# A decoder layer with 128 experts: the shared expert's work spread over 54 instead of 26 of the 64 expert pairs

### What does this kernel compute?

```python
D_MODEL = 1024; N_EXPERTS = 128; TOP_K = 8; D_EXPERT = 256; D_SHARED = 256; ROUTED_SCALE = 2.5

def moe_ffn(x, prm):
    xt = x.reshape(n_tok, D)
    scores = jax.nn.sigmoid(xt @ prm['w_router'])
    _, idx = lax.top_k(scores + prm['b_router'], TOP_K)
    ...
    # for each chosen (token, expert): h = silu(xb @ w_e1[e]) * (xb @ w_e3[e]);  acc[tok] += (h @ w_e2[e]) * gate
    routed = ...
    shared = (jax.nn.silu(xt @ prm['w_s1']) * (xt @ prm['w_s3'])) @ prm['w_s2']
    return shared + routed

# in the layer:
y = layer_norm(ALPHA * h + moe_ffn(h, prm), prm['ln2_g'], prm['ln2_b'], LN_EPS)
```

### What was edited?

The four late groups of the first layer move to the even pairs 4, 12, 20 and 28, and the second layer's five tiles to the pairs 36, 37, 40, 41 and so on up to 52, 53. The condition around both holds up to pair 53 instead of 25. On TensorE the common condition `i > 7` ahead of the tiles' conditions is gone, with the two waits now inside tile 0. On VectorE and ScalarE the work goes by one condition for each group or tile, with fixed addresses instead of computed ones.

```diff
+LATE_AT, BASE_AT = (1, 3, 5, 7), 9
 ... TensorE
-                    with pe.If((NP // 2) * r + i < 13):
+                    with pe.If((NP // 2) * r + i < 2 * (BASE_AT + NTT)):
                         if v == 0:
                             for g in range(4):
-                                with pe.If(i < 4 + g):
-                                    with pe.If(i > 2 + g):
+                                with pe.If(i < 2 * LATE_AT[g] + 1):
+                                    with pe.If(i > 2 * LATE_AT[g] - 1):
                                         shared_late(g)
-                        with pe.If(i > 7):
-                            pe.wait_ge(sem("shared_down_loaded"), 16)
-                            pe.wait_ge(s_base, 17)
-                            for t in range(NTT):
-                                with pe.If(i < 9 + t):
-                                    with pe.If(i > 7 + t):
-                                        (shared_rows if t < SUMMED else base)(t, v)
+                        for t in range(NTT):
+                            with pe.If(i < 2 * (BASE_AT + t) + 1):
+                                with pe.If(i > 2 * (BASE_AT + t) - 1):
+                                    if t == 0:
+                                        pe.wait_ge(sem("shared_down_loaded"), 16)
+                                        pe.wait_ge(s_base, 17)
+                                    (shared_rows if t < SUMMED else base)(t, v)
 ... ScalarE
-                    if u in (0, 2):
-                        with act.If((NP // 4) * r + i < 4 - u // 2):
-                            with act.If(i > 1 - u // 2):
-                                act.wait_ge(s_sh, 2 * i + u // 2)
-                                act.activation(ssil[:, 0, :], m.ps[7][:, 0:THIRD], ACT.Silu).then_inc(s_ss, 1)
+                    if u == 0:
+                        with act.If((NP // 4) * r + i < LATE_AT[3] + 1):
+                            for g in range(4):
+                                with act.If(i < LATE_AT[g] + 1):
+                                    with act.If(i > LATE_AT[g] - 1):
+                                        act.wait_ge(s_sh, 3 + g)
+                                        act.activation(ssil[:, 0, :], m.ps[7][:, 0:THIRD], ACT.Silu).then_inc(s_ss, 1)
 ... VectorE
-                    with dve.If((NP // 4) * r + i < (7 if u < 2 else 6)):
-                        if u == 0:
-                            with dve.If(i < 4):
-                                with dve.If(i > 1):
-                                    dve.wait_ge(s_ss, 2 * i)
 ...
+                    if u < 2:
+                        with dve.If((NP // 4) * r + i < BASE_AT + NTT):
+                            if u == 0:
+                                for g in range(4):
+                                    with dve.If(i < LATE_AT[g] + 1):
+                                        with dve.If(i > LATE_AT[g] - 1):
+                                            j, x = (0, 2) if g == 0 else (1, g - 1)
+                                            dve.wait_ge(s_ss, 3 + g)
+                                            dve.tensor_tensor(sact[:, j, third(x)], m.ps[7][:, THIRD:2 * THIRD], ssil[:, 0, :],
+                                                              ALU.mult).then_inc(s_sa, 1)
+                                            if g == 3:
+                                                shared_samples()
+                            for x in range(SUMMED, NTT):
+                                with dve.If(i < BASE_AT + x + 1):
+                                    with dve.If(i > BASE_AT + x - 1):
+                                        dve.wait_ge(s_bp, 17 + 2 * x + u)
+                                        dve.wait_ge(s_res, 16 * NTT - 16)
+                                        rows = res[:, x, 512 * u:512 * u + 512]
+                                        dve.scalar_tensor_tensor(out=rows, in0=rows, scalar=ALPHA, in1=m.ps[7][:, :],
+                                                                 op0=ALU.mult, op1=ALU.add).then_inc(s_base, 1)
```

More of the change, by code:

```diff
@@ L2243, in scalar @@
                     act.activation(yg[:, u % 2, 512:D], p_y[:, :], ACT.Copy, scale=found[:, u, 2:3]).then_inc(s_ya, 1)
-                    if u in (0, 2):
-                        with act.If((NP // 4) * r + i < 4 - u // 2):
-                            with act.If(i > 1 - u // 2):
-                                act.wait_ge(s_sh, 2 * i + u // 2)
-                                act.activation(ssil[:, 0, :], m.ps[7][:, 0:THIRD], ACT.Silu).then_inc(s_ss, 1)
+                    if u == 0:
[5 more added lines that the diff above has]
+                                        act.activation(ssil[:, 0, :], m.ps[7][:, 0:THIRD], ACT.Silu).then_inc(s_ss, 1)
                     if u == 2:
-                        with act.If((NP // 4) * r + i < 4):
-                            with act.If(i > 2):
+                        with act.If((NP // 4) * r + i < LATE_AT[3] + 1):
+                            with act.If(i > LATE_AT[3] - 1):
                                 act.wait_ge(s_sa, 6)
```

### Where does the old version spend its time?

The page is one execution under the profiler, slowest core; times in us unless marked ns, Lnnn a source line. Parts: engine busy times, 40 slices in busy tenths (PEclk is TensorE's granted clock), DMA queues, the critical chain, the costliest instruction groups (busy, mean ns, idle before and its releaser), DMA issues.

```text
span 1918.9 us, 34467 instructions
## 1 busy us (share of the span) xinstructions
PE 1854.2 (97%) x12982; PEld 1200.2 (63%) x12982; DVE 621.4 (32%) x1561; ACT 400.3 (21%) x928; POOL 365.7 (19%) x529
## 2 busy tenths in 40 slices
PE   7999999999999999999999999999999999999997
PEld 6857777888888885565556555555555555555552
DVE  1296765784224312621211222212121111111113
ACT  0114455552220101311111111111111111111113
POOL 1000000888883000011111111111111111111110
PEclk8999999999999999999999999999999999999999
DMA  4443222011244325389999999999999999999996
GB/s 121 145 134 119 91 67 50 3 36 37 69 151 111 112 79 197 156 340 420 416 394 373 409 420 407 383 385 420 421 420 420 421 421 421 420 421 420 420 415 241
DMA packets 162071, 523.14 MB, mean 273 GB/s; under 512 B 23157, under 2 KB 90023, under 8 KB 111685
## 3 DMA queue, kind: packets, MB, share of 16 engines
q1 hardware_dynamic: 139737, 482.05, 64.4%
q0 software_dynamic: 20640, 37.04, 5.3%
q10 hardware_dynamic: 1620, 3.05, 0.5%
HBM read 517.80 MB, written 41.42 MB: 291 GB/s over the span
## 4 chain that ended last, share of the span: by engine, by line
PE 75%; DMA 18%; DVE 2%; issue 1%; ACT 1%; DVEq 1%; SPq 0%; ACTq 0%; POOLq 0%
PE bank L2111 17%; DMA arena<-in_w_e 16%; PE bank L1460 9%; PE bank L2137 8%; PE bank L522 5%; PE bank L1467 5%; PE bank L558 4%; PE bank L1218 4%; PE bank L2022 4%; PE bank L1956 3%; PE bank L2053 3%; PE bank L2046 2%; PE bank L1982 2%; PE bank L547 1%; PE bank L2124 1%
## 5 line engine op out<-in xcount | busy, mean ns | idle before, releaser
L2111 PE MATMUL bank<-arena 128*64 128x256 f32 x4096 | 458.7, 380 | 18.6 <-DMA arena<-in_w_e 16.4
L2111 PEld LDWEIGHTS bank<-arena 128*64 128x64 f32 x4096 | 294.1, 137 | 197.0 <-issue 38.6
L2137 PE MATMUL bank<-arena 128*64 128x512 f32 x1024 | 247.9, 605 | 0.0
L2422 DVE TENSOR_TENSOR arena<-bank,arena 128x256 f32<-128x256 f32 x64 | 27.2, 425 | 553.7 <-ACT arena L2239 553.7
L1460 PE MATMUL bank<-arena 128*128 128x276 f32 x768 | 182.6, 396 | 0.0
L1926 POOL DMA_INDIRECT arena<-h_rows,index x66 | 66.9, 1013 | 563.2 <-PE bank L2053 504.1
L2137 PEld LDWEIGHTS bank<-arena 128*64 128x64 f32 x1024 | 62.1, 136 | 170.2 <-issue 73.1
L1460 PEld LDWEIGHTS bank<-arena 128*128 128x128 f32 x768 | 145.7, 190 | 32.3
L2022 PE MATMUL bank<-arena 128*128 128x512 f32 x264 | 141.5, 619 | 0.9 <-ACT arena L2243 0.9
L1942 POOL DMA_INDIRECT routed_rows<-arena,index x64 | 64.6, 1009 | 379.8 <-ACT arena L2243 371.5
L1218 PE MATMUL bank<-arena 64*64 64x64 f32 (+2 forms) x2816 | 118.4, 238 | 11.7 <-DVE arena L1324 3.9
(11 more groups left out here) (351 smaller groups left out, 1958.1 us busy)
## 6 DMA issues: line engine op xcount, KB each, us to landing
arena<-in_w_e SPq DMA_DIRECT2D x384, 1024.0 KB
arena<-in_w_in SPq DMA_DIRECT2D x50, 512.0 KB, 4.2
arena<-routed_rows SPq DMA_DIRECT2D x7, 1024.0 KB, 20.5
arena<-routed_rows SPq DMA_DIRECT2D x12, 512.0 KB, 12.4
arena<-in_w_mem_kv SPq DMA_DIRECT2D x4, 1024.0 KB, 5.9
arena<-in_cache_mem_k SPq DMA_DIRECT2D x8, 512.0 KB, 4.7
arena<-in_cache_mem_v SPq DMA_DIRECT2D x8, 512.0 KB, 5.6
arena<-in_w_out SPq DMA_DIRECT2D x2, 2048.0 KB, 12.3
```

The source lines that it names most:

```text
L2111: mm = pe.matmul(p_gu[t * S:(t + 1) * S, x * DE:(x + 1) * DE], xt[:, v, c, t * S:(t + 1) * S], w13[2 * v + t][:, x, c, :], start=(c == 0), ...
L2137: mm = pe.matmul(p_y[t * S:(t + 1) * S, :], hidT[:, j, t * S:(t + 1) * S], w2[2 * v + t][:, j, h * 512:(h + 1) * 512], start=(j == 0), sto ...
```

### How fast was the old version?

| | |
|---|---|
| time, median of 3 runs (lowest, highest) | 1916.72 us (1915.35, 1919.9) |
| the profiled execution: span | 1918.9 us |
| TensorE matmul busy | 1854.2 us, 97% |
| VectorE, ScalarE, GpSimd busy | 621.4, 400.3, 365.7 us |
| DMA | 523.14 MB, mean 273 GB/s |
| chain that ended last | PE 75%, DMA 18% (arena<-in_w_e 16%) |
| expert pairs in the span | from 826.8 us to about 1874 us |

### What was predicted before the run?

TensorE, with exposed tests, was to bound the first 54 pairs instead of the weight loads. Gaps +45, earlier gaps -5 and weight waits -21 gave +19 us, and 1934 us was predicted, range 1914 to 1945 us.

### What happened to the run time?

Run time went up by 1.8%.

The changed kernel takes 1950.26 us (median of 4 runs, 1949.08 to 1952.04) against 1917.39 us before (median of 4 runs, 1915.35 to 1919.9). The ratio is 1.0178, with a 95% interval of 1.0162 to 1.0193: 1.8% slower, about 33 us. The profiled execution took 1949.4 us.

The account below looks back on a forecast made before the run.

Parts of the forecast that it names:

- Tests are not free, and TensorE's queue hides only a few: On TensorE's queue behind each pair: about five skips are hidden, each further skipped tile adds 0.26 us of idle TensorE.
- TensorE is the limit as long as the tests run, and the late weight waits vanish: Loop over expert pairs: about 17 us a pair against the loads' 16.2 us for 54 pairs; late weight waits, 21 us, vanish.
- The predicted term: Late pairs of the loop: spreading the shared expert's work wins back the 21 us that late weight waits cost.
- The sum of the gaps, "about 45 us": TensorE's exposed tests behind idle pairs, even 1.5 to 2 us, odd 0.5 us: about 45 us over 27 iterations, 5 before.
- The other side, "tests hidden, then 1897 us": Skipped conditions stay mostly hidden on TensorE, loads bind from the start without a pause: about 1897 us; faster given 0.12.

### Why the prediction had the direction and mechanism right, and the size wrong

The forecast was 1934 us in a range of 1914 to 1945 us, slower with a chance of 0.82. Measured were 1950.26 us.

**The main cause of the slowdown** is the conditions that TensorE evaluates behind each pair, not the moved work. The change keeps them running for 56 pairs instead of 26, and drops the common condition ahead of the tiles' tests. With the work spread as changed, and gates put around the tests, the kernel took 1902.17 us, 48 us less than the changed kernel and 14 us less than the one before. With the work left where it was before and only the tests lengthened, it took 1934.49 us, 18 us more than before. With only the dropped common condition put back into the changed kernel it took 1910.59 us: this one condition undoes 40 of the 48 us.

**Tests are not free, and TensorE's queue hides only a few: right.** The prediction read this from gaps in the kernel before that grow by 0.26 us for each further skipped tile (0.28, 0.54 and 0.80 us). The changed kernel has 1.85 us of idle time behind an even pair with nine tests of two nested conditions and 0.84 us behind an odd one with five. The Trainium skill, page "Advanced Engine Details and Errata", section "Control Flow Timing", gives about 108 ns for a compare-and-branch. By that rule a condition that is passed and falls through to the next costs about what the runs show: as the five tiles passed, one at a time, the odd pair's period above 15.28 us fell from 1.06 to 0.93, 0.79, 0.66, 0.49 and 0.41 us, 0.13 us on average for each first condition that failed instead of passing on to a second. A skipped one costs more than that rule alone makes of it: four more skips raised the exposed time from 0.4 to 1.1 us, 0.17 us or more for each, and in the kernel before one more made the gap 0.26 us longer. Why a skipped condition costs more than a passed one, no run here shows.

**TensorE is the limit as long as the tests run, and the late weight waits vanish: right.** The prediction put it at 54 pairs; the condition holds for 56. Before, TensorE waited 16.4 us for weights in the loop, 21.0 us counted from start to start; after, 0 us. The predicted term was 21 us.

**The sum of the gaps, "about 45 us": this step failed.** Measured are 62 us above 15.28 us a pair and the work. The prediction priced a pair without work at 1.5 to 2 us (even) and about 0.5 us (odd). Its 45 us agree with these prices only if the pairs with work are left out: 18 even and 22 odd ones in its 27 iterations give 38 to 47 us, while 27 of each would give 54 to 68. In the trace, over 28 iterations:

- **Odd pairs were the mis-sized term.** Put at about 0.5 us for five tests, they took 1.06 us up to pair 35 and less behind: the 23 odd pairs without work cost 23.8 us instead of 11.5 (1.6 us of this is a slower first group of matmuls in pair 1, 8.74 instead of 7.13 us, and not a gap). Part is that idle time is not the whole cost: the pair with 0.84 us of idle time takes 1.06 us longer. Another part may be that the loop's own end stands behind the odd pair on the same queue. The runs show it by two places with the same five skipped conditions. In the changed kernel with one common condition put back, they cost nothing behind even pair 30 (it starts at 1306.21 us, the next at 1321.49 us). In the kernel before with only its tests lengthened, they cost 0.35 to 0.41 us behind odd pairs. That the loop's end is the difference is argued from these two places, not measured by itself.
- Even pairs were sized well: the 19 without work cost 35.5 us, 1.1 to 2.5 us each, where 1.5 to 2 us each make 28.5 to 38.
- The 14 pairs with work have exposed tests too, 2.5 us together, which such a sum leaves out.

With 61.9 in the place of 45, and the 4.4 us of gaps and 21.0 us of weight waits of the kernel before taken off, the sum is +36.5 us, and the loop measured +36.1 us.

**The other side, "tests hidden, then 1897 us": close, but too low.** With the tests gated the kernel took 1902.17 us. The prediction took back the whole 21 us by which the loop exceeds TensorE's own time. The loads need about 16.2 us a pair. TensorE needs 15.28 us, and about 16.0 us with the work spread over all 64 pairs, so the loads still bind: with the DMA at 416 GB/s on average the loop took 1034.3 us, 14 us under the kernel before, and TensorE still waited 6.1 us for weights. Spreading was a sound way to keep the loads running; it was worth 14 us, and the ungated tests cost 48.

**ScalarE and VectorE**, whose conditions grew too, were left out of the sum, rightly: all of their new conditions were in the kernel that took 1902.17 us.

### What carries over to other kernels?

In a rolled loop whose engine has no slack, count the conditions that an iteration without the work evaluates, not those with it, and put one common gate ahead of a list of tests: here one more condition, `i > 17`, gave back 40 of the 48 us that all gates together gave back. When gaps behind a queue are priced, take the period from start to start, not the idle time shown, price each kind of iteration from a row of its own kind, and price the last part of a rolled body apart, since it hid fewer conditions here (that the loop's end is the reason is argued, not shown). When work is moved so that a DMA stream need not pause, look first whether the stream or the engine needs more time for an iteration: here the stream's own time was the floor.

### What did the runs show of the hardware?

Conditions on TensorE's queue were hidden behind queued matmuls up to about five skipped ones behind an even pair (15.28 us from start to start with five), while five behind an odd pair cost about 0.4 us. Beyond that a skip added 0.17 to 0.26 us and a condition that is passed about 0.13 us. The granted clock stayed full, so none of this is the clock: these are gaps of 0.2 to 2.3 us in a busy TensorE. The loop began at 822.0 to 826.8 us in the five profiles, although the code ahead of it is the same in all; what moves it by up to 5 us is open, and it weighs in comparisons of single spans.
